# The samples' key selection inside the prompt's bit search

### Which function is being tuned?

```python
def index_scores(q_idx, w_idx, k_idx):
    dots = jnp.einsum('bthd,bsd->bths', q_idx, k_idx).astype(jnp.float32)
    w = w_idx.astype(jnp.float32) * (IDX_HEADS * IDX_DIM) ** -0.5
    return jnp.einsum('bths,bth->bts', jax.nn.relu(dots), w)

def select_keys(scores, q_pos, n_keys, k_top):
    k_pos = jnp.arange(n_keys)
    causal = k_pos[None, None, :] <= q_pos[None, :, None]
    _, idx = lax.top_k(jnp.where(causal, scores, NEG_BIG), k_top)
    valid = idx <= q_pos[None, :, None]
    return idx, valid

def sparse_attend(q, kg, vg, valid):
    logits = jnp.einsum('bqhd,bqkhd->bqhk', q, kg).astype(jnp.float32) * HEAD_DIM ** -0.5
    logits = jnp.where(valid[:, :, None, :], logits, -jnp.inf)
    p = jax.nn.softmax(logits, axis=-1)
    return jnp.einsum('bqhk,bqkhd->bqhd', p.astype(vg.dtype), vg)
```

### Which lines change?

The samples' scores are computed ahead of the bit search instead of behind it; their 8 rows of 1025 keys are added to its second group as a seventh tile. The score of the new key and its three loads move there too. The loads from memory are issued on ScalarE's queue after group qi, and TensorE turns the rows after group q and waits until they are copied. The selection and its mask in the attention stage are gone. Each normalising pass there also adds up its output into a spare column.

```diff
                                  ACT.Copy, scale=(IDX_HEADS * IDX) ** -0.5).then_inc(s.wi, 1)
-        if name == "k":
-            act.wait_ge(s.smp_out, 32)
-            act.wait_ge(s_io.x_away, 16)
-            for dst, src in ((m.wib, o.wi_s), (m.qib, o.qi_s)):
-                act.dma_start(dst, src.rearrange("(a b) c -> a (b c)", a=1)
-                              .to_broadcast([P, dst.shape[1]])).then_inc(s.bcast, 16)
         if name == "qi":
...
                                      .rearrange("p a n -> p (a n)")[:, :w], ACT.Relu).then_inc(s.relu, 1)
+            act.wait_ge(s.smp_out, 32)
+            act.wait_ge(s_io.x_away, 16)
+            act.wait_ge(s.dram, 32)
+            for dst, src in ((m.wib, o.wi_s), (m.qib, o.qi_s)):
+                act.dma_start(dst, src.rearrange("(a b) c -> a (b c)", a=1)
+                              .to_broadcast([P, dst.shape[1]])).then_inc(s.bcast, 16)
+            act.dma_start(m.newi[:, IDX_HEADS, :], o.ki_s).then_inc(s.new_in, 16)
+            act.dma_start(m.newi[:, :IDX_HEADS, :].rearrange("p h d -> p (h d)"), o.qi_s).then_inc(s.new_in, 16)
+            act.dma_start(m.sm8[:, 0:IDX_HEADS], o.wi_s).then_inc(s.new_in, 16)
...
     def after(name):
+        if name == "q":
+            pe.wait_ge(s.tev, 3 * (TMAJ_BEFORE["q"] + 4))
+            smp_pe_rows(nc, pe, m, s)
+            pe.wait_ge(s.taken, 2)
         if name != "qi":
...
     run_units(pe, unit, after)
-    smp_pe_rows(nc, pe, m, s)
...
     dve.wait_ge(s_io.x_away, 16)
+    smp_dve_scores(nc, dve, m, s, s_io)
     tile = lambda b: m.score[:, SCORE_AT[b]:SCORE_AT[b] + (b + 1) * P]
-    best_keys(nc, dve, Steps(dve, s.steps), m, ([tile(b) for b in (7, 4, 3)], [tile(b) for b in (6, 5, 2)]), TOPK,
-              m.work)
-    smp_dve_scores(nc, dve, m, s, s_io)
+    best_keys(nc, dve, Steps(dve, s.steps), m,
+              ([tile(b) for b in (7, 4, 3)], [tile(b) for b in (6, 5, 2)] + [m.row]), TOPK, m.work)
...
 def sel_memory(sb, m):
-    m.sel_i = sb("selection_bits", [P, 6, NB - 2], I32)
-    m.sel_n = sb("selection_counts", [P, 3, NB - 2])
+    m.sel_i = sb("selection_bits", [P, 6, NB - 1], I32)
+    m.sel_n = sb("selection_counts", [P, 3, NB - 1])
...
             t = first[g] + q
-            w = tiles[t].shape[-1]
+            r, w = tiles[t].shape
             last["counts"].append(steps.issued(V.tensor_scalar(
-                work[:, q % 2, :w], tiles[t], limit[:, t:t + 1], 0.0, op, ALU.add, accum_out=out[:, t:t + 1])))
+                work[:r, q % 2, :w], tiles[t], limit[:r, t:t + 1], 0.0, op, ALU.add, accum_out=out[:r, t:t + 1])))
         last["counts"] = []
...
-    steps.done(V.memset(found, 0), V.memset(bit, 1))
+    steps.done(V.memset(found, 0), V.memset(bit, 1), V.memset(m.sel_n[:], 0.0))
     steps.done(V.tensor_scalar(bit, bit, 31, None, ALU.logical_shift_left))
...
     for q, t in enumerate(tiles):
-        w = t.shape[-1]
-        equal, place = work[:, 0, :w], work[:, 1, :w]
-        lim = limit[:, q:q + 1]
+        r, w = t.shape
+        equal, place = work[:r, 0, :w], work[:r, 1, :w]
+        lim = limit[:r, q:q + 1]
         steps.done(V.tensor_scalar(equal, t, lim, None, ALU.is_equal))
...
                                         op1=ALU.bypass))
-        steps.done(V.scalar_tensor_tensor(out=equal, in0=place, scalar=need[:, q:q + 1], in1=equal,
+        steps.done(V.scalar_tensor_tensor(out=equal, in0=place, scalar=need[:r, q:q + 1], in1=equal,
                                           op0=ALU.is_le, op1=ALU.mult))
...
         dve.wait_ge(s.inv, 2 * n + e + 1)
-        nc.vector.tensor_scalar(m.prob[:, n % 2, e, :w], m.prob[:, n % 2, e, :w], m.st[:, n % 2, e, 2:3], None,
-                                ALU.mult).then_inc(s.scaled, 1)
+        nc.vector.tensor_scalar(m.prob[:, n % 2, e, :w], m.prob[:, n % 2, e, :w], m.st[:, n % 2, e, 2:3], 0.0,
+                                ALU.mult, ALU.add, accum_out=m.st[:, n % 2, e, 3:4]).then_inc(s.scaled, 1)
...
     sp.dma_start(m.vnew, o.v_s).then_inc(s.small_out, 16)
-    sp.dma_start(m.newi[:, IDX_HEADS, :], o.ki_s).then_inc(s.small_out, 16)
-    sp.dma_start(m.newi[:, :IDX_HEADS, :].rearrange("p h d -> p (h d)"), o.qi_s).then_inc(s.small_out, 16)
-    sp.dma_start(m.sm8[:, 0:IDX_HEADS], o.wi_s).then_inc(s.small_out, 16)
     sp.wait_ge(s.ln_out, 1)
...
     V.tensor_reduce(m.sk, m.dot, AX.X, ALU.add).then_inc(s.rows, 1)
+    ip = m.sm8[:, 32:].rearrange("p (h d) -> p h d", h=IDX_HEADS)
+    dve.wait_ge(s.new_in, 16 * 3)
+    steps.done(V.tensor_tensor(ip, m.newi[:, :IDX_HEADS, :],
+                               m.newi[:, IDX_HEADS:, :].to_broadcast([TS, IDX_HEADS, IDX]), ALU.mult))
+    steps.done(V.tensor_reduce(m.sm8[:, 4:8], ip, AX.X, ALU.add))
+    steps.done(V.tensor_scalar(m.sm8[:, 4:8], m.sm8[:, 4:8], 0.0, None, ALU.max))
+    steps.done(V.tensor_tensor(m.sm8[:, 4:8], m.sm8[:, 4:8], m.sm8[:, 0:4], ALU.mult))
+    steps.done(V.tensor_reduce(m.row[:, NK - 1:NK], m.sm8[:, 4:8], AX.X, ALU.add))
     for r in range(2):
...
                       m.ps[:TS, 7, :].rearrange("s (q p) -> s q p", q=4)).then_inc(s.taken, 1)
+    dve.wait_ge(s.taken, 2)
...
     def new_keys():
-        dve.wait_ge(s.small_out, 96)
-
-        ip = m.sm8[:, 32:].rearrange("p (h d) -> p h d", h=IDX_HEADS)
-        link(V.tensor_tensor(ip, m.newi[:, :IDX_HEADS, :],
-                             m.newi[:, IDX_HEADS:, :].to_broadcast([TS, IDX_HEADS, IDX]), ALU.mult))
-        link(V.tensor_reduce(m.sm8[:, 4:8], ip, AX.X, ALU.add))
-        link(V.tensor_scalar(m.sm8[:, 4:8], m.sm8[:, 4:8], 0.0, None, ALU.max))
-        link(V.tensor_tensor(m.sm8[:, 4:8], m.sm8[:, 4:8], m.sm8[:, 0:4], ALU.mult))
-        link(V.tensor_reduce(m.row[:, NK - 1:NK], m.sm8[:, 4:8], AX.X, ALU.add))
-
+        dve.wait_ge(s.small_out, 48)
         link(V.tensor_tensor(m.qkn[:, 0, :], m.qkn[:, 0, :], m.qkn[:, 1, :], ALU.mult))
         link(V.tensor_reduce(m.sm8[:, 8:16], m.qkn[:, 0, :].rearrange("p (h d) -> p h d", h=N_HEADS), AX.X, ALU.add))
-
-    def select(n):
-        for r in range((n - AT_TOP) * ROUNDS, (n - AT_TOP + 1) * ROUNDS):
-            V.max(m.sm8[:, 24:32], m.row).then_inc(s.top, 1)
-            dve.wait_ge(s.top, 2 * r + 1)
-            V.match_replace(out=m.row, in_to_replace=m.sm8[:, 24:32], in_values=m.row,
-                            imm_value=TAKEN).then_inc(s.top, 1)
-            dve.wait_ge(s.top, 2 * r + 2)
-
-    def mask():
-        link(V.tensor_scalar(m.row, m.row, TAKEN / 2, NEG, ALU.is_gt, ALU.mult))
-        dve.sem_inc(s.rows, 1)
-
         V.tensor_scalar(m.sm8[:, 16:24], m.sm8[:, 8:16], HD ** -0.5, m.row[:, NK - 1:NK], ALU.mult,
...
-    stages = {AT_NEW: new_keys, AT_MASK: mask, AT_SOFT: maxima,
+    stages = {AT_NEW: new_keys, AT_SOFT: maxima,
               AT_SOFT + 1: subtract, AT_SOFT + 2: totals, AT_PV: probabilities, AT_OUT + 1: outputs}
...
             stages[n]()
-        elif AT_TOP <= n < AT_MASK:
-            select(n)
     return before
...
     def biases():
-        pe.wait_ge(s.rows, 1)
         for j in range(PER_ROW):
...
     def before(n):
-        if n == AT_MASK + 1:
+        if n == AT_MASK:
             biases()
...
```

More of the change, by code:

```diff
@@ L393 @@
 MIX_SEMS = ("hi", "lo", "mm", "ev", "tr", "tev", "staged", "ki_copied", "wi_T", "wi", "smp_T", "smp_out", "dots", "relu",
-            "score", "chain", "steps", "gate_out", "dram", "bcast", "rows", "turned", "taken", "link", "raw0", "raw1")
+            "score", "chain", "steps", "gate_out", "dram", "bcast", "rows", "turned", "taken", "link", "raw0", "raw1", "new_in")
 def each_unit(engine, body):
@@ L930 @@
 SMP_SEMS = ("small", "small_out", "qb_in", "c", "pc", "tree",
-            "rows", "top", "mask_T", "k0", "k1", "v0", "v1", "kdone", "ln_out", "ln_in",
+            "mask_T", "k0", "k1", "v0", "v1", "kdone", "ln_out", "ln_in",
             "peak", "exp", "total", "ready", "olo", "vmm", "diag", "columns", "clear")
 AT_NEW = 1
-AT_TOP = AT_NEW + 1
-ROUNDS = 4
-AT_MASK = AT_TOP + TOPK // 8 // ROUNDS
+AT_MASK = 2
 AT_SOFT = 18
@@ L958, in smp_views @@
     h = m.spare
-    ends = np.cumsum([2 * TP, TS * IDX_HEADS * IDX, PER_ROW * IDX_HEADS * IDX, TS * PER_ROW * IDX_HEADS,
+    ends = np.cumsum([2 * (TP + 8), TS * IDX_HEADS * IDX, PER_ROW * IDX_HEADS * IDX, TS * PER_ROW * IDX_HEADS,
                       TS * PER_ROW, TS * IDX_HEADS]).tolist()
```

### Where does the old version spend its time?

The page is one execution under the profiler, slowest core; times in us unless marked ns, Lnnn a source line. Parts: engine busy times, 40 slices in busy tenths (PEclk is TensorE's granted clock), DMA queues, the critical chain, the costliest instruction groups (busy, mean ns, idle before and its releaser), DMA issues.

```text
span 3099.1 us, 40801 instructions
## 1 busy us (share of the span) xinstructions
PE 2627.8 (85%) x16047; PEld 2442.3 (79%) x16047; DVE 1332.8 (43%) x2705; ACT 626.2 (20%) x1099; POOL 897.1 (29%) x549
## 2 busy tenths in 40 slices
PE   5999999999859999964467657688879999999996
PEld 4999999999847899962242445478769999999995
DVE  2222222222337999969973353234342222222224
ACT  4211111111133323312242110410141111111103
POOL 2522223322141111219910060032153323222210
PEclk7999999999979999986677555789989999999998
DMA  3211111110021222242204210161011211111101
GB/s 96 65 45 41 42 42 49 55 48 27 32 88 41 84 87 86 93 155 82 109 28 163 40 16 0 47 212 48 23 60 43 67 42 42 55 42 41 42 14 55
DMA packets 182797, 189.55 MB, mean 61 GB/s; under 512 B 18524, under 2 KB 164176, under 8 KB 179784
## 3 DMA queue, kind: packets, MB, share of 16 engines
q1 hardware_dynamic: 162632, 133.19, 14.3%
q0 software_dynamic: 2944, 35.65, 3.1%
q10 hardware_dynamic: 17072, 18.51, 1.7%
HBM read 160.10 MB, written 25.78 MB: 60 GB/s over the span
## 4 chain that ended last, share of the span: by engine, by line
PE 52%; DVE 11%; ACT 3%; issue 3%; DMA 1%; POOL 1%; SPq 0%; ACTq 0%; DVEq 0%; POOLq 0%
PE ps L232 16%; PE ps L574 13%; PE ps L248 8%; PE ps L1813 3%; PE ps L1799 3%; DVE probs L864 2%; DVE k_index_T_high L1110 1%; DVE new_small L1108 1%; PE ps L1513 1%; ACT probs L892 1%; PE ps L1553 1%; PE ps L1483 1%; PE ps L1195 1%; PE ps L1511 1%; POOL normed_split L110 1%
## 5 line engine op out<-in xcount | busy, mean ns | idle before, releaser
L232 PE MATMUL ps<-normed_split,f_weights_split 128*128 128x344 f32 x6336 | 1016.0, 323 | 26.1 <-issue 14.0
L232 PEld LDWEIGHTS ps<-normed_split,f_weights_split 128*128 128x128 f32 x6336 | 1011.0, 190 | 29.0 <-issue 15.3
L248 PE MATMUL ps<-f_hidden_split,f_down_split 128*128 128x344 f32 x3168 | 505.1, 321 | 12.2 <-issue 12.2
L248 PEld LDWEIGHTS ps<-f_hidden_split,f_down_split 128*128 128x128 f32 x3168 | 501.8, 189 | 12.9 <-issue 12.7
L279 DVE TENSOR_TENSOR f_hidden<-f_silu,ps 128x344 f32<-128x344 f32 x132 | 67.6, 512 | 878.2 <-PE ps L232 869.8
L574 PE MATMUL ps<-normed_split,in_weights_split 128*128 128x344 f32 (+1 forms) x2520 | 407.9, 323 | 14.9 <-POOL normed_split L110 13.7
L574 PEld LDWEIGHTS ps<-normed_split,in_weights_split 128*128 128x128 f32 (+1 forms) x2520 | 399.8, 188 | 19.3 <-POOL normed_split L110 14.4
L289 DVE SCALAR_TENSOR_TENSOR x_T<-ps,x_T 128x344 f32<-128x344 f32 x528 | 272.7, 516 | 232.5 <-PE ps L248 232.5
L196 POOL TENSOR_TENSOR f_hidden_split<-f_hidden,f_hidden_split 128x344 fp32r<-128x344 f32 x132 | 122.8, 930 | 596.2 <-DVE f_hidden_split L282 596.2
L188 POOL TENSOR_TENSOR f_weights_split<-f_weights_raw,f_weights_split 128x1024 fp32r<-128x1024 f32 x88 | 210.2, 2410 | 81.1 <-ACT f_weights_split L150 81.1
L202 POOL TENSOR_TENSOR f_down_split<-f_down_raw,f_down_split 128x1024 fp32r<-128x1024 f32 x44 | 104.2, 2389 | 436.0 <-ACT f_down_split L166 436.0
(11 more groups left out here) (302 smaller groups left out, 2504.7 us busy)
## 6 DMA issues: line engine op xcount, KB each, us to landing
f_weights_raw<-in_w_gate SPq DMA_DIRECT2D x44, 512.0 KB, 3.9
f_weights_raw<-in_w_up SPq DMA_DIRECT2D x44, 512.0 KB, 4.3
f_down_raw<-in_w_down SPq DMA_DIRECT2D x44, 512.0 KB, 3.6
in_weights_raw<-in_w_in SPq DMA_DIRECT2D x34, 512.0 KB, 3.8
gates_T<-projected ACTq DMA_DIRECT2D x16, 516.0 KB, 2.6
gates<-gates_T SPq DMA_DIRECT2D x16, 516.0 KB, 4.5
x_meanwhile<-x_T SPq DMA_DIRECT2D x1, 4128.0 KB, 14.7
x_T<-x_meanwhile SPq DMA_DIRECT2D x1, 4128.0 KB, 17.5
```

The lines of the kernel that those rows point to most:

```text
L232: mm = nc.tensor.matmul(m.ps[:, NCH * half + c, :CH], m.wh[:, 2 * e + half, a, k * P:(k + 1) * P], m.xn[:, k, b, cols(c)], start=(k == 0 a ...
L248: mm = nc.tensor.matmul(m.ps[:, 6 + n % 2, :CH], m.dh[:, e, a, o * P:(o + 1) * P], m.hh[:, 2 * par + e, b, cols(c)], start=(e == 0 and t = ...
```

### What were the times without the change?

| what | value |
|---|---|
| median of 3 runs | 3101.11 us (3092.49 to 3111.54) |
| profiled execution, its own time | 3100.94 us |
| its span in the trace | 3099.1 us |
| mean granted TensorE clock | 0.894 |

### What happened to the run time?

The edit hardly moved the run time (-0.4%).

| | before | after |
|---|---|---|
| median of 20 runs each | 3097.38 us (3083.76 to 3111.54) | 3087.0 us (3075.62 to 3102.34) |
| ratio, with 95% interval | 1 | 0.996 (0.9945 to 0.9976) |
| span of the profiled execution | 3099.1 us | 3073.8 us |

The kernel became 12 us faster by the ratio (7 to 17 us), inside the predicted range. The two profiled executions differ by 25 us, more than the medians: the profiled one of after lies 11 us under its own median, and 8.6 us of the difference stand before the changed code is reached (the masks on the diagonal begin at 970.48 and at 961.85; in the six profiled executions of this document they begin anywhere from 961.85 to 982.59).

The account below looks back on a forecast made before the run. It took VectorE to bound the projection stage and GpSimd's chain the attention stage up to step 18. The barrier's +59 us and the -68 us behind it sum to -9 us: 3092 us predicted, between 3072 and 3114.

Parts of the forecast that it names:

- The projection stage ends 59 us later: End of the projection stage: VectorE ends near 1427, the barrier moves by +59 us, and TensorE, done near 1370, waits.
- The tile: Bit search on VectorE: the seventh tile adds 33 counting passes of about 1.3 us, 43 us, and about 6 us of masks.
- The delays: Bit search on VectorE: a few delays by GpSimd were to fall away; no size given.
- GpSimd's chain stays at 191 us behind the barrier and becomes the bound; 68 us come back: Attention stage: GpSimd's reduction of the samples' key products sets step 18, which before came 259 us behind the barrier.
- VectorE would reach step 18 150 to 165 us behind the barrier: Attention stage: with selection and slow normalising cut, steps take 5 to 9 us, so VectorE arrives before GpSimd's chain ends.
- The narrow tiles' normalising is a little dearer: Normalising passes of the narrow tiles: a little dearer; no size given.
- The sum of -9 us: Whole kernel: +59 us at the barrier and -68 us in the attention stage make -9 us.
- the two large terms: The barrier moving by +59 us and the 68 us given back in the attention stage.
- the removed selection: Attention stage on VectorE: the samples' selection, 78 us, goes.
- the shorter normalising: Attention stage on VectorE: about half of the slow normalising passes goes; 3.3 us for 896 columns, 1.2 expected with the accumulator.

### Why was the prediction right, and what it did not see?

The main cause of the outcome: the change takes 114 us of busy time off VectorE between the barrier and step 18 of the attention stage (202.2 to 88.4 us) and makes the projection stage 53 us longer, and of the first only 73 us count, because from then on GpSimd's reduction of the samples' cached keys, which step 18 on VectorE needs, sets the pace. Another 5.5 us are lost behind step 18. The sides nearly cancel, and the kernel gains 12 us of 3097 (ratio 0.996, 0.9945 to 0.9976). With four of GpSimd's five folding passes left out the changed kernel fell to 3048.9 us and VectorE's wait for GpSimd from 48.9 to 1.4 us; without the seventh tile it fell to 3034.7 us. Both sides of the balance are thus shown.

Point by point:

- *The projection stage ends 59 us later.* It was 53.0. The search started 53.7 us behind the diagonal masks, as forecast (54). Search and masks took 393 us and not 400: they grew by 42 us where the prediction added 49 for the tile and took about 1 off for delays by GpSimd. The tile is the mis-sized term. It has 34 counting passes of 1.27 us, but in each of the 32 rounds a pass lengthens the round by 1.00 us only: rounds in which nothing is held up last 8.28 us before and 9.28 us after, from one 1024-wide pass to the next. Its other two passes add 1.2 us each and its masks 6.4 us, together 41 us. The delays did not fall away: before, 24 integer steps of the rounds were held up beside GpSimd's weight passes by 41.5 us in all and three instructions behind the rounds by 5.3 us; after, 27 integer steps by 47.9 us and nothing behind the rounds. Timeline of before, then of after:

```profile
1054.46 2.24 DVE L715 TENSOR_TENSOR selection_bits<-selection_bits 128x3 int32<-128x3 int32 x1
...
1085.68 1.28 DVE L727 TENSOR_SCALAR_CACHE_REDUCE x_T<-scores,selection_bits 128x1024 f32<-128x1024 f32 x1 [0.34 <-DVE selection_bits L715]
...
1093.97 1.28 DVE L727 TENSOR_SCALAR_CACHE_REDUCE x_T<-scores,selection_bits 128x1024 f32<-128x1024 f32 x1 [0.34 <-DVE selection_bits L715]
```

```profile
1121.90 1.28 DVE L733 TENSOR_SCALAR_CACHE_REDUCE x_T<-scores,selection_bits 128x1024 f32<-128x1024 f32 x1 [0.23 <-DVE selection_bits L721]
...
1131.18 1.28 DVE L733 TENSOR_SCALAR_CACHE_REDUCE x_T<-scores,selection_bits 128x1024 f32<-128x1024 f32 x1 [0.23 <-DVE selection_bits L721]
```

- *GpSimd's chain stays at 191 us behind the barrier and becomes the bound; 68 us come back.* The bound was right. 72.6 us came back, since GpSimd itself got faster: its chain took 186 us, its 1024-wide folds 2.39 us instead of 2.62, its 512-wide ones 1.27 instead of 1.52. With the accumulator output alone on the kernel before the chain took 185.4 us, and with the moved selection and plain passes 192.7 us, so the shortening goes with the accumulating passes.
- *VectorE would reach step 18 150 to 165 us behind the barrier.* It was ready at 137 us. The time does not hang on this term, as VectorE waits there.
- *The narrow tiles' normalising is a little dearer.* It was named but not counted. From step 18 to the samples' last output 5.5 us were lost. In the kernel with the accumulator alone this stretch grew by 4.8 us, with the moved selection alone by 1.2 us, so most of it goes with the dearer passes: 0.61 us and 0.08 us for reading the sum instead of 0.42 us at 384 columns. TensorE's mean granted clock in the stretch was 0.67 before, after and with the accumulator alone, and 0.66 with the moved selection alone, so it does not account for the difference.
- *The sum of -9 us* against -14 between the landmarks and -12 by the ratio. That it came so near is partly luck: the two large terms were off by 6.0 and 4.6 us in the kernel's favour, and the 5.5 us that were not counted went against it.

What the prediction did not see is how unlike the two parts are. It added up the removed selection and the shorter normalising and let GpSimd's chain cap both. The runs parted them: the accumulator output alone, on the kernel before, took 3069.1 us (ratio 0.9901), and the moved selection alone 3104.3 us (1.0018, interval with 1 in it). So the small second part of the change carries the gain, and the large first part costs about 18 us on top of it (0.996 against 0.9901): it pays 53.0 us at the barrier for the 41.2 us by which step 18 comes nearer to it (227.4 to 186.2 us). With 0.7 us behind step 18 that makes 12.5 us between the landmarks of the two traces; the other 5 us are within the intervals of the two ratios.

The slow passes are held up by GpSimd. In the kernel before a plain 896-wide pass took 3.29 us on average and the first two plain 768-wide ones 4.16 and 2.57 us while GpSimd was reducing, and 0.62 us at 768 columns as soon as GpSimd had ended (from 1569.83 on). With the accumulator output every pass of one width took the same time, 1.28, 1.15 and 1.01 us at 1024, 896 and 768 columns, with GpSimd busy beside it. The Trainium skill, page "SBUF — State Buffer", section "Who interferes with whom", says that the two engines share a pair of SBUF ports as an exclusive lock held for a whole instruction, and that `tensor_scalar` can run in a mode that takes it but "not the form that also writes out its accumulator". By that rule the accumulating passes keep clear of GpSimd, and the trace agrees: with the moved selection alone a plain pass that began 0.07 us after an 8.82 us product on GpSimd took 9.31 us and ended 0.56 us behind it.

### What carries over to other kernels?

Where VectorE and GpSimd work side by side, look for one form of instruction on VectorE whose durations scatter (0.7 to 9.3 us here at 896 and 1024 columns) and that ends just behind GpSimd's; a form that is slower by itself but keeps clear of the other engine may be the gain (31 us here for an unused sum). Before work is moved across a barrier, add up both sides: 53 us were put where VectorE and TensorE ended together, and the next bound, GpSimd, lay only 68 us below the old one. And when a change has two parts, time each alone; the whole hid that one of them was better without the other.

### What did the runs show of the hardware?

- A pass over 8 partitions costs what one over 128 does: 1.27 us for 8x1025 and 1.28 us for 128x1024 (counting passes of the search).
- An accumulator output raises a 1024-wide fp32 pass in SBUF from 0.75 us (a plain `is_equal` pass in the search's masks, nothing beside it) to 1.28 us, and 0.08 us for reading the sum. The normalising pass itself, unhindered, went from 0.49 to 0.75 us at 512 columns and from 0.29 to 0.35 us at 128. Beside GpSimd the plain form took 0.69 us (896 columns) to 9.31 us (1024 columns) in the run of the moved selection alone.
- Size is no shelter: an 8x8 plain pass (64 elements) took 1.47 us in the changed kernel and 9.55 us with the moved selection alone, where it ended 0.04 us behind an 8.83 us product on GpSimd that had begun 0.68 us after it. An 8x512 product of two SBUF inputs took 9.79 us in the kernel before and 0.88 us with the moved selection alone. The same section of the Trainium skill's page "SBUF — State Buffer" names two SBUF inputs as a second way into the lock when GpSimd reads. The 8x512 product's duration agrees with it: it ran from 1414.35 to 1424.14, and GpSimd's product beside it from 1414.75 to 1423.58.
- The hindrance goes both ways: GpSimd's chain of the same work took 190.7 us with plain passes on VectorE (the kernel before), 185.4 and 186.0 us with accumulating ones, and 192.7 us with plain ones that met it more often (the moved selection alone).
- Integer steps of three columns on VectorE took 0.17 us, and up to 2.40 us beside a 2.40 us pass of GpSimd: in the bit search of the kernel before 24 such steps lost 41.5 us, and each of them ended within 0.3 us of the end of a GpSimd pass.
